# Reordering the second half of a recurrent mixer: one merge pipeline, Gram products inside it, out projection split by input

### What is the reference?

```python
def mixer_ab(h, ...):
    proj = h @ w_in
    p = proj[..., :COLS_RWKV]
    p = p + shift_mu * (p_prev - p)
    r, k, v, d_w, d_a, d_g = split_cols(p, ...)
    ...
    y = rwkv7_scan(rh, hs(decay), kh, vh, kk, hs(a))
    # S_t = S_{t-1} diag(w_t) - (S_{t-1} kk_t)(kk_t*a_t)^T + v_t k_t^T ;  y_t = S_t r_t
    mu = jnp.mean(y, axis=-1, keepdims=True)
    yc = y - mu
    y = yc * lax.rsqrt(jnp.mean(yc * yc, axis=-1, keepdims=True) + GN_EPS)
    y = y.reshape(b, t, D_RWKV) * lnx_g + lnx_b
    bonus = jnp.sum(rh * kh * r_k, axis=-1, keepdims=True) * vh
    y_a = (y + bonus.reshape(b, t, D_RWKV)) * g
    glu = c_val * jax.nn.sigmoid(c_gate)
    conv = lax.conv_general_dilated(glu, conv_w, ...31 taps, depthwise...) + conv_b
    y_b = jax.nn.silu(layer_norm(conv, conv_ln_g, conv_ln_b, CONV_LN_EPS))
    return jnp.concatenate([y_a, y_b], axis=-1) @ w_out
```

### Which lines change?

The merge levels become one pipeline of 24 steps: step i issues the N D product of i, and the updates of i - 2, with semaphores that count single steps and no barrier between levels. The twelve key and beta Gram products ("fills") are issued one per step inside it, through banks 0 and 2; ScalarE copies them out and GpSimd masks them (VectorE did both in one operation before). VectorE adds the identity to N, GpSimd adds the shifted value rows, and the bonus work of GpSimd comes behind the taps. ScalarE waits for both the value rows and the bonus product ahead of the pipeline, since the shifted rows and k_new lie in memory that its copies of the fills and its scaled taps will overwrite. The first w products, the key part of the outputs and of the state are left open in PSUM and finished when u is there. The out projection is split by input half: the convolution half first, then the recurrent half, into four banks. `whole_unit(1, 1)` moves between two groups of row transposes. The slots of w_out and of D, DT, Z change places.

```diff
--- before.py
+++ after.py
...
     N_t, D_t, DT_t, Z_t = ([wf[s][:, g * HALF:(g + 1) * HALF].rearrange("p (a t) -> p a t", a=4) for g in range(4)]
-                           for s in range(4))
+                           for s in (0, 3, 2, 1))
...
-    gram_bank = (1, 3, 0, 2)
+    start_bank, z_bank, fill_bank = (1, 3, 4, 5), (1, 3), (0, 2)
+    FILLS = [("key", u) for u in range(4)] + [("beta", g) for g in range(2)] + [("key", u) for u in range(4, 8)] + [("beta", g) for g in (2, 3)]
+    FIRST_FILL, FIRST_TAP = 3, 14
...
-        for h in range(2):
-            half_panel(w_ab, HALF, 2 + h, h)
+        half_panel(w_ab, HALF, 2, 1)
+        half_panel(w_ab, HALF, 3, 0)
...
-            pool.wait_ge(SEM["gram_ready"], c.next("gram_ready"))
-            pool.tensor_tensor(N_t[g], N_t[g], four(ident[:, :]), ALU.add).then_inc(SEM["n_ready"], 1)
             pool.wait_ge(SEM["n_ready"], c.next("n_ready"))
-            pool.tensor_tensor(DT_t[g], N_t[g], four(pair_t), ALU.mult).then_inc(SEM["dt_ready"], 1)
+            pool.tensor_tensor(DT_t[g], N_t[g], four(pair_t), ALU.mult).then_inc(SEM["dt0_ready"], 1)
+        shift(kp, kq, "prev1_ld")
+        pool.wait_ge(SEM["v_out"], c.next("v_out"))
+        pool.wait_ge(SEM["prev1_ld"], c.next("prev1_ld", 64))
+        pool.tensor_tensor(rv_t, rv_t, kp, ALU.add).then_inc(SEM["v_in"], 1)
         pool.wait_ge(SEM["late_ld"], c.next("late_ld", 16 * 6))
         pool.wait_ge(SEM["rk_ready"], c.next("rk_ready"))
         product(r_t, r_t, k_new)
         pool.tensor_tensor(r_t, r_t, both(r_k), ALU.mult).then_inc(SEM["rk_made"], 1)
...
+                t, m = b_grams[n], four(gram_m[:, 1, :])
+            pool.tensor_tensor(t, t, m, ALU.mult).then_inc(SEM["gram_made"], 1)
         pool.wait_ge(SEM["tap0"], c.next("tap0"))
         for n in range(CONV - 1):
             pool.wait_ge(SEM["tap_in"], c.next("tap_in"))
@@ -570,6 +575,12 @@
                 pool.wait_ge(SEM["tap"], c.next("tap"))
...
-        prep(3)
...
-        for g in range(4):
-            take_rows(g, ROW_A)
-        prep(1)
-        for g in range(4):
-            take_rows(g, ROW_R)
+            act.activation(dst[i % 4], bank[at + i % 2][:, :].rearrange("p (a t) -> p a t", a=4), ACT.Copy).then_inc(SEM[to], 1)
+
+        def take_gram(f):
+            kind, n = FILLS[f]
+            act.wait_ge(SEM["gram_mm"], c.next("gram_mm"))
+            if kind == "key":
+                act.activation(k_grams[n // 2][:, 2 * (n % 2):2 * (n % 2) + 2, :, :],
+                               bank[fill_bank[f % 2]][:, :].rearrange("p (a w t) -> p a w t", a=2, w=2), ACT.Copy)\
+                   .then_inc(SEM["gram_cp"], 1)
+            else:
+                act.activation(b_grams[n], bank[fill_bank[f % 2]][:, :].rearrange("p (a t) -> p a t", a=4), ACT.Copy)\
...
+        for g in (0, 2):
+            take_rows(g, ROW_A, 4 + g)
+        prep(3)
+        for g in (1, 3):
+            take_rows(g, ROW_A, 4 + g)
+        for g in range(2):
+            take_rows(g, ROW_R, 6 + g)
+        prep(1)
+        for g in range(2, 4):
+            take_rows(g, ROW_R, 4 + g)
+        c.count("gram_mm", 4)
+        act.wait_ge(SEM["v_in"], c.next("v_in"))
+        act.wait_ge(SEM["rk_made"], c.next("rk_made"))
         n = 0
-        for m in range(1, 7):
-            for g in range(4):
-                if m < 6:
-                    copied(D_t, g, 4, "d_mm", "d_ready")
-                copied(DT_t, g, 6, "dt_mm", "dt_ready")
-                for _ in range(2 if g == 3 else 1):
+        for i in range(24):
+            if i < 20:
+                copied(D_t, i, 4, "d_mm", "d_ready")
+            copied(DT_t, i, 6, "dt_mm", "dt_ready")
+            if 0 <= i - FIRST_FILL < len(FILLS):
+                take_gram(i - FIRST_FILL)
+            if i == 17:
+                taken(w_s, 0, 0, "w_mm", "w_ready")
+            if i >= FIRST_TAP:
+                for _ in range(3):
                     tap(n)
                     n += 1
         act.wait_ge(SEM["tap"], c.next("tap", CONV - 1))
-        taken(w_s, 0, 4, "w_mm", "w_ready")
-        taken(u_s, 0, 5, "u_mm", "u_ready")
-        taken(w_s, 1, 1, "w_mm", "w_ready")
-        taken(u_s, 1, 3, "u_mm", "u_ready")
+        taken(u_s, 0, 4, "u_mm", "u_ready")
+        taken(w_s, 1, 2, "w_mm", "w_ready")
 
...
-        y_squares(0)
+        def out_x(b, r, bk):
+            act.wait_ge(SEM["tr"], c.next("tr"))
+            act.activation(xTh[:, 4 * r:4 * r + 4, b * P:(b + 1) * P], bank[bk][:, :].rearrange("p (k t) -> p k t", k=4), ACT.Copy)\
+               .then_inc(SEM["xt_hi"], 1)
+
         for b in range(TB):
             silu_conv(b)
+        taken(u_s, 1, 4, "u_mm", "u_ready")
+        y_squares(0)
+        out_x(0, 1, 6)
+        out_x(1, 1, 7)
         y_squares(1)
+        out_x(0, 0, 4)
+        out_x(1, 0, 5)
         c.count("gen1", 3)
         c.count("gen0", 3)
-        for b in range(TB):
...
-        def key_grams(u):
-            dve.wait_ge(SEM["gram_mm"], c.next("gram_mm"))
-            dve.tensor_tensor(k_grams[u // 2][:, 2 * (u % 2):2 * (u % 2) + 2, :, :],
-                              bank[4 + u % 4][:, :].rearrange("p (a w t) -> p a w t", a=2, w=2),
-                              gram_m.rearrange("p (a w) t -> p a w t", a=1).broadcast_to([P, 2, 2, P]), ALU.mult)\
-               .then_inc(SEM["gram_ready"], 1)
+        def with_identity(g, behind):
+            dve.wait_ge(SEM["gram_ready"], c.so_far("gram_ready") + behind)
+            dve.tensor_tensor(N_t[g], N_t[g], four(ident[:, :]), ALU.add).then_inc(SEM["n_ready"], 1)
 
...
-        for g in range(2):
-            masked(N_t[g], gram_bank[g], gram_m[:, 0, :], "gram_mm", "gram_ready")
-        mixed_in(rv_t, kp, "prev1_ld").then_inc(SEM["v_in"], 1)
-        for g in range(2, 4):
-            masked(N_t[g], gram_bank[g], gram_m[:, 0, :], "gram_mm", "gram_ready")
+        for g in (0, 2):
+            for q in range(2):
+                masked(N_t[g + q], start_bank[g + q], gram_m[:, 0, :], "gram_mm", "gram_ready")
+            for q in range(2):
+                with_identity(g + q, q + 1)
+            c.count("gram_ready", 2)
+        c.count("gen0")
+        unmixed(rv_t, mu_v, 0, 1)
+        dve.sem_inc(SEM["v_out"], 1)
+        for g in range(4):
+            masked(D_t[g], start_bank[g], pair_m, "turned", "d0_ready")
         low(1)
-        dve.wait_ge(SEM["v_in"], c.next("v_in"))
         dve.wait_ge(SEM["cw_ready"], c.next("cw_ready"))
-        for u in range(4):
-            key_grams(u)
         dve.wait_ge(SEM["lo1"], c.so_far("lo1"))
-        for g in range(4):
-            masked(D_t[g], gram_bank[g], pair_m, "turned", "d_ready")
-        for u in range(4, 8):
-            key_grams(u)
-        tap(0)
-        for g in range(4):
-            masked(b_grams[g], 4 + g, gram_m[:, 1, :], "gram_mm", "gram_ready")
-        dve.wait_ge(SEM["rk_made"], c.next("rk_made"))
-        dve.tensor_reduce(bonus, r_t.rearrange("p b (h n) -> p (b h) n", n=HD), X, ALU.add).then_inc(SEM["bonus_done"], 1)
-        j = 1
-        for m in range(1, 7):
-            for g in range(4):
-                masked(Z_t[g], gram_bank[g], merge_m[m], "z_mm", "zp_ready")
-                for _ in range(2 if g % 2 and m < 5 else 1):
-                    if j < CONV:
-                        tap(j)
-                        j += 1
-        while j < CONV:
-            tap(j)
-            j += 1
+        j = 0
+        for i in range(24):
+            masked(Z_t[i % 4], z_bank[i % 2], merge_m[i // 4 + 1], "z_mm", "zp_ready")
+            if i == 6:
+                dve.wait_ge(SEM["rk_made"], c.next("rk_made"))
+                dve.tensor_reduce(bonus, r_t.rearrange("p b (h n) -> p (b h) n", n=HD), X, ALU.add).then_inc(SEM["bonus_done"], 1)
+            for _ in range(2 if i % 2 and i > 3 else 1):
+                if j < CONV:
+                    tap(j)
+                    j += 1
+        assert j == CONV
         dve.wait_ge(SEM["dve"], c.so_far("dve"))
...
         dve.wait_ge(SEM["post_made"], c.next("post_made"))
-        centred(0)
         dve.wait_ge(SEM["convT"], c.next("convT", TB))
         for b in range(TB):
             conv_stats(b)
@@ -1619,13 +1651,16 @@
             dve.wait_ge(SEM["rstd"], c.next("rstd"))
             dve.scalar_tensor_tensor(y_conv[:, b, :], y_conv[:, b, :], rstd[:, b:b + 1], conv_b, ALU.mult, ALU.add)\
                .then_inc(SEM["conv_n"], 1)
+        centred(0)
+        out_x(0, 1, 6)
+        out_x(1, 1, 7)
         spread(0)
+        centred(1)
         gated_y(0)
-        centred(1)
         spread(1)
+        out_x(0, 0, 4)
         gated_y(1)
-        for b in range(TB):
-            take_x(b)
+        out_x(1, 0, 5)
...
-        whole_unit(1, 1, outs(0))
...
+        for g in (0, 2):
+            turn_rows(g, (alpha, beta), 4 + g)
...
+        def fill(f):
+            kind, n = FILLS[f]
+            if f > 1:
+                pe.wait_ge(SEM["gram_cp"], c.next("gram_cp"))
```

(264 more changed lines are left out.)

42 lines of the change are left out of this document (15 added, 27 removed).

### What does the profiler show before the change?

The page is one execution under the profiler, slowest core; times in us unless marked ns, Lnnn a source line. Parts: engine busy times, 40 slices in busy tenths (PEclk is TensorE's granted clock), DMA queues, the critical chain, the costliest instruction groups (busy, mean ns, idle before and its releaser), DMA issues.

```text
span 2489.6 us, 29665 instructions
## 1 busy us (share of the span) xinstructions
PE 2400.3 (96%) x11556; PEld 1982.6 (80%) x11556; DVE 1452.3 (58%) x1565; ACT 1080.6 (43%) x1335; POOL 156.8 (6%) x182
## 2 busy tenths in 40 slices
PE   6999998999999999999999999798999999999998
PEld 5888887888888888778878887697888888777887
DVE  3545766754655667675456456884545545645544
ACT  4434445343443444544444444352444444545442
POOL 0001000000000000000000002531000000100000
PEclk9999999999999999999999999998999999999999
DMA  6666434655655554355565565203556556343552
GB/s 215 206 208 214 172 136 150 203 171 186 207 179 187 199 201 170 135 186 184 187 211 179 186 219 175 72 1 128 179 191 198 182 189 201 114 141 119 190 191 92
DMA packets 281236, 426.57 MB, mean 171 GB/s; under 512 B 11747, under 2 KB 193635, under 8 KB 281136
## 3 DMA queue, kind: packets, MB, share of 16 engines
q1 hardware_dynamic: 272768, 399.67, 48.5%
q0 software_dynamic: 7520, 25.37, 3.3%
q10 hardware_dynamic: 864, 0.36, 0.1%
HBM read 422.49 MB, written 1.05 MB: 170 GB/s over the span
## 4 chain that ended last, share of the span: by engine, by line
PE 82%; DVE 11%; ACT 2%; POOL 2%; issue 2%; DMA 1%; SPq 1%; DVEq 0%; POOLq 0%; ACTq 0%
PE bank L1786 24%; PE bank L1788 24%; PE bank L1787 24%; DVE wl L1072 4%; PE bank L2196 2%; PE bank L1886 1%; PE bank L1833 1%; POOL rstd L445 1%; DVE stats L1107 1%; DVE arena L1538 1%; SPq L341 1%; DVE x L1116 1%; DVE y L1174 1%; PE bank L1988 1%; DVE y L1141 1%
## 5 line engine op out<-in xcount | busy, mean ns | idle before, releaser
L1072 DVE TENSOR_TENSOR wl<-wf,wh 128x2048 fp32r<-128x2048 f32 x355 | 808.1, 2289 | 414.6 <-ACT wh L616 414.1
L1786 PE MATMUL bank<-wh,xTh 128*128 128x512 f32 x2336 | 932.5, 399 | 35.1 <-DVE xTl L1086 27.1
L1788 PE MATMUL bank<-wh,xTl 128*128 128x512 f32 x2336 | 915.0, 392 | 0.0
L1787 PE MATMUL bank<-wl,xTh 128*128 128x512 f32 x2336 | 914.2, 391 | 0.0
L616 ACT ACTIVATE wh<-wf 128x2048 fp32r<-128x2048 f32 x355 | 673.3, 1915 | 249.0 <-PE bank L1788 244.4
L1786 PEld LDWEIGHTS bank<-wh,xTh 128*128 128x128 f32 x2336 | 443.0, 190 | 128.9 <-DVE xTl L1086 29.8
L1788 PEld LDWEIGHTS bank<-wh,xTl 128*128 128x128 f32 x2336 | 442.3, 189 | 94.8
L1787 PEld LDWEIGHTS bank<-wl,xTh 128*128 128x128 f32 x2336 | 443.4, 190 | 88.0 <-issue 0.7
L1786 PE MATMUL bank<-wh,hTh 128*128 128x512 f32 x704 | 277.0, 393 | 0.1
L1788 PE MATMUL bank<-wh,hTl 128*128 128x512 f32 x704 | 274.5, 390 | 0.0
L1787 PE MATMUL bank<-wl,hTh 128*128 128x512 f32 x704 | 274.0, 389 | 0.0
(11 more groups left out here) (317 smaller groups left out, 1555.8 us busy)
## 6 DMA issues: line engine op xcount, KB each, us to landing
wf<-in_ffn_w SPq DMA_DIRECT2D x160, 512.0 KB, 4.8
wf<-in_w_in SPq DMA_DIRECT2D x52, 1024.0 KB, 5.3
wf<-in_ffn_w SPq DMA_DIRECT2D x44, 1024.0 KB, 5.1
wf<-in_ffn_w_down SPq DMA_DIRECT2D x44, 1024.0 KB, 5.0
wf<-in_ffn_w_gate SPq DMA_DIRECT2D x80, 512.0 KB, 4.0
wf<-in_ffn_w_up SPq DMA_DIRECT2D x80, 512.0 KB, 4.9
wf<-in_w_branch SPq DMA_DIRECT2D x16, 1024.0 KB, 5.2
wf<-in_c_w_in SPq DMA_DIRECT2D x14, 1024.0 KB, 5.9
```

The lines of the kernel that those rows point to most:

```text
L1072: dve.tensor_tensor(wl[s], wf[s], wh[s].bitcast(f32), ALU.subtract).then_inc(SEM[f"lo{s}"], 1)
L1786: pe.matmul(o, lh, rh, start=start, stop=False)
L1787: pe.matmul(o, lh, rl, start=False, stop=False)
L1788: return pe.matmul(o, ll, rh, start=False, stop=stop)
```

### How long did it take before?

| | |
|---|---|
| measured time, median of 3 | 2491.26 us (2489.08 to 2492.93) |
| the profiled execution | 2491.37 us, span 2489.6 us |
| TensorE busy | 2400.3 us (96%) |
| VectorE, ScalarE, GpSimd busy | 1452.3, 1080.6, 156.8 us |
| mean granted TensorE clock | 0.985 |
| GpSimd busiest in the 40 slices | slices 25 to 27 |

### What was predicted before the run?

TensorE was taken to set the pace over about 165 us; 23.5 us of idle and clock gain less 6 and 2.5 us lost left 15 us, 2476, taken as 2475 us for waits removed in the solve; range 2465 to 2484.

### What happened to the run time?

The kernel now needs 0.61% more time.

The changed kernel takes 2505.76 us (median of 4, 2505.03 to 2506.54) where the kernel before took 2490.17 us beside it: ratio 1.0061, 95% interval [1.0049, 1.0073]. It is 15 us slower; the forecast was 15 us faster.

A forecast was written before the change was run, and what follows sets the result against it.

The forecast's parts named there:

- what bounds the stage: Mixer's second half and out projection, about 165 us: TensorE sets the pace, and the merge loop is dense.
- products only move: Mixer's second half and out projection: no product disappears, so the gain is idle time and clock, together 23.5 us.
- grows by the fills: Merge loop: twelve fills move in and lengthen it by 11.4 us, to near 75 us, which is no new cost.
- VectorE was no bound: Merge loop: VectorE's taps of 49.8 us and masks of some 16 us stay under the loop's near 75 us.
- 8.6 us of gain: Before the merge loop: TensorE's idle time there, 8.6 us, counted as gained.
- gave 6 us back: Before the merges: ScalarE waits for value rows and bonus product, TensorE runs out of banks, 6 us lost.
- the tail keeps about 2.5 us of new waits: Tail: new waits on the second row block's norm, about 2.5 us lost.
- 8.5 us of idle ahead of the projection: Before the out projection: TensorE's idle time there, 8.5 us, counted as gained.
- 6.4 us of low clock: Two slow stretches behind the loop, 7.50 us at clock 0.50 and 8.10 us at 0.67: 6.4 us gained.
- a further 1 us: Solve: the open sums also remove waits there, so 2475 us was taken instead of 2476.
- The forecast's path to a slower kernel: Merge loop: interleaved fills couple four engines, 24 rounds lose 1 us each beside a late start, about 2500 us; slower: 3%.

### Why was the prediction wrong?

**Main cause.** The change took work off the critical stretch, but at four places it put what TensorE needs next behind work that it does not depend on, in queues that run in program order:

- u is the result of the solve. The copy of the first u waited for GpSimd's last tap, since u had been given the memory of the scaled taps: 5.09 us of TensorE idle.
- The copy of the second u stood behind the SiLU of the convolution: 4.80 us.
- The products of the convolution half of the out projection stood behind the transposes of the gated half: 6.12 us.
- The norm that the next transposes need stood behind a split of weights, and that behind transposes which stood behind 60 products: 8.56 us.

Together 24.6 us, where the kernel before idled 3.80 + 7.86 + 0.49 = 12.2 us from its last merge to the same point. In all, from a marker ahead of the change to the second block's transposes of the next layer part, TensorE's idle time grew from 27.3 to 34.9 us and its busy time from 160.5 to 167.2 us for the same 1109 instructions: 14.3 us, nearly the whole loss. With nothing changed but these orders, the order of the projection's last parts, the place of one VectorE wait and the memory of u, both fell, to 21.5 and 159.7 us, and the kernel took 2483.56 us, ratio 0.9966 to the kernel before, where the change as made had 1.0061: 0.0095 x 2491 = 24 us. The merge pipeline with its Gram products stayed in that kernel, dense for 81.17 us where it was 81.96 us, so it is not what made the change slow. By the steps between the ratios, the two u copies with VectorE's wait for the bonus work moved down gave about 11 us of it, the two turns about 8 us, and the earlier release of a weight slot about 4 us (the intervals of this last step overlap). The Trainium skill, page "PSUM — Partial Sum Buffer", section "Engine vs sequencer instructions", says that the queues of ScalarE, VectorE and GpSimd are strict FIFO. The traces here agree: the second u was ready at 1703.09 us and was copied at 1707.26, right behind the SiLU.

**Right: what bounds the stage, and that products only move.** The forecast said the loop is bound by TensorE and grows by the fills. The pipeline was 81.96 us busy of 81.97, against a forecast of near 75; the first products of w and of the outputs moved in too, which the forecast had not counted. VectorE was no bound inside it, busy 57.94 us.

**Right in direction, not in mechanism: the idle time ahead of the loop.** The forecast took 8.6 us of gain and gave 6 us back, because ScalarE would wait for GpSimd's bonus product and TensorE would run out of banks. From the first turned rows until TensorE runs dense it idled 14.7 us before and 3.23 + 7.10 = 10.3 us after, 4.4 us regained. ScalarE did wait 10.91 us for that product, but TensorE's last two waits there end on VectorE's masks: 2.75 us on one that stood behind a weight split of 2.28 us, and 4.35 us on one that stood behind four tap operations. Three of these took 5.17 us beside GpSimd's passes.

**Wrong: "the tail keeps about 2.5 us of new waits".** This step failed. The forecast credited 8.5 us of idle ahead of the projection and 6.4 us of low clock as gain, set 2.5 us of new waits against them, and took a further 1 us because waits in the solve would go. It did not follow each queue through the solve and the exit. The waits from the last merge on came to 24.6 us against 12.2 before: 12.4 us more, where the forecast had 6 us less. Those in the solve grew from 3.80 to 9.89 us. The clock followed the waits: behind the one of 5.09 us the granted clock was 0.50, the lower of its two levels (7.60 us from 1692.0 us on), and 16 products took 3.68 us that take 2.00 us in the run without that wait. So the 6.4 us were not gained either; TensorE was busy 2406.3 us after and 2400.3 before. All of this could have been read before any run: the memory that u shares with the scaled taps, the SiLU ahead of the second u and the turns ahead of or behind products all stood in the code of the change.

**Wrong: the way it would be slower.** The forecast's path to a slower kernel was that each of 24 rounds waits for the slowest engine. No round waited once the pipeline ran. The time came from behind the loop. That this path's 2500 us lies near the measured 2505.76 is luck.

**What stays open.** With the orders mended the gain is about 8 us, not 15. In that kernel TensorE still waits 7.8 us for the first masks, 4.4 us for the SiLU and 3.1 us at the exit. Moving GpSimd's five bonus passes into the pipeline, to shorten the SiLU wait, gained nothing (2484.44 us). Whether the first masks can come earlier was not tried; in the change as made ScalarE's first two copies ended at 1602.44 us, as late as the mask that TensorE waited for, so both would have to come earlier.

### What carries over to other kernels?

When a stage is reordered, follow every result that the bottleneck engine needs next through the queue of the engine that delivers it: what stands ahead of it in program order, and what that waits for in turn. Freeing one such wait alone may show nothing: with only the first u freed the kernel took 2503.74 us against 2505.76, since the wait for the second u grew from 4.80 to 12.73 us; free the chain and then measure. Memory shared by two tiles is an order as well: here it tied the first u to the last convolution tap.

### What did the runs show of the hardware that was not expected?

VectorE's tap operations, whose elements are read from SBUF and written there, took several times as long beside GpSimd's passes over 1024 elements. Three tap operations (256 f32 elements in each partition) took 1.05 us together beside an idle GpSimd before, and 5.17 us beside such passes after. VectorE before, with GpSimd idle from 1599.3 to 1605.5 us:

```profile
1600.89 1.05 DVE L1535 TENSOR_SCALAR arena<-y,arena 128x256 f32<-128x256 f32 x3
```

And VectorE and GpSimd after:

```profile
1596.57 5.17 DVE L1568 TENSOR_SCALAR arena<-y,arena 128x256 f32<-128x256 f32 x3
...
1596.46 2.39 POOL L548 TENSOR_TENSOR arena<-arena 128x1024 f32<-128x1024 f32 x1
1598.93 2.34 POOL L562 TENSOR_TENSOR arena<-arena,row 128x1024 f32<-128x1024 f32 x1
```

Two GpSimd passes end at 1598.85 and 1601.27 us, and VectorE's three taps at 1601.74. The GpSimd passes were not longer for it, 2.39 and 2.34 us against 2.35 before. So a pass that moves to an idle GpSimd can be paid in VectorE's time: with the five bonus passes moved into the pipeline, VectorE's 90 later tap operations took 54.0 us instead of 43.5, one of its masks came late, and the gain was gone. VectorE's masks, which read their products from PSUM, took 0.68 to 0.69 us beside GpSimd's passes as elsewhere. The Trainium skill, page "SBUF — State Buffer", section "SBUF: two separate sides", describes a port pair that VectorE and GpSimd share as an exclusive lock held for the whole instruction. The durations here agree with it, though no run isolated the port.
